# Load order, item order and the placing of steps in a streaming encoder trunk on eight cores

**Trace summary.** The page is one execution under the profiler, slowest core; times in us unless marked ns, Lnnn a source line. Parts: engine busy times, 40 slices in busy tenths (PEclk is TensorE's granted clock), DMA queues, the critical chain, the costliest instruction groups (busy, mean ns, idle before and its releaser), DMA issues.

```text
span 497.6 us, 9995 instructions; the slowest of 8 cores (493.0 to 497.6 us)
## 1 busy us (share of the span) xinstructions
PE 481.1 (97%) x3835; PEld 449.4 (90%) x3835; DVE 236.3 (47%) x832; ACT 169.1 (34%) x479; POOL 94.1 (19%) x295
## 2 busy tenths in 40 slices
PE   7999899799989999999999999999999999999997
PEld 7795599676679999999999999999899999999997
DVE  0734899796732245555552003533424555561004
ACT  2522435223452332222331115564344333331222
POOL 3030056501000322222220001340021222120000
PEclk9999999999999999999999999999999999999999
DMA  8992008943004988788878758999589999999971
GB/s 207 321 312 95 0 2 259 306 198 126 3 1 156 307 274 272 260 253 261 261 233 283 253 178 275 279 348 313 190 264 314 308 321 313 326 290 310 332 258 50
DMA packets 20534, 115.88 MB, mean 233 GB/s; under 512 B 3956, under 2 KB 4836, under 8 KB 9606
## 3 DMA queue, kind: packets, MB, share of 16 engines
q1 hardware_dynamic: 19846, 113.74, 70.8%
q0 software_dynamic: 496, 1.46, 0.7%
q10 hardware_dynamic: 144, 0.03, 0.0%
HBM read 113.42 MB, written 1.81 MB: 232 GB/s over the span
## 4 chain that ended last, share of the span: by engine, by line
PE 85%; DVE 6%; DMA 5%; ACT 1%; SPq 1%; issue 1%; POOL 0%; ACTq 0%; DVEq 0%; POOLq 0%
PE psum L946 29%; PE psum L968 11%; PE psum L1075 11%; PE psum L969 10%; DMA ring<-in_weights 3%; PE psum L1059 3%; PE psum L1060 2%; PE psum L656 2%; DMA xk<-in_xk 2%; PE psum L671 2%; DVE bias_s L1477 1%; PE psum L666 1%; PE psum L817 1%; PE psum L747 1%; PE psum L778 1%; PE psum L676 1%
## 5 line engine op out<-in xcount | busy, mean ns | idle before, releaser
L946 PE MATMUL psum<-xg,ring 128*128 128x148 f32 (+1 forms) x832 | 105.6, 289 | 0.0
L946 PEld LDWEIGHTS psum<-xg,ring 128*128 128x128 f32 x832 | 104.8, 190 | 0.4 <-ACT xg L1266 0.3
L968 PE MATMUL psum<-ring,xg 128*84 128x128 f32 x416 | 79.9, 274 | 0.0
L969 PE MATMUL psum<-xg,ring 128*128 128x84 f32 x416 | 72.8, 256 | 0.0
L969 PEld LDWEIGHTS psum<-xg,ring 128*128 128x128 f32 x416 | 62.8, 191 | 0.0
L1075 PE MATMUL psum<-hidden,ring 128*128 128x146 f32 (+1 forms) x440 | 54.1, 285 | 0.0
L1075 PEld LDWEIGHTS psum<-hidden,ring 128*128 128x128 f32 x440 | 53.9, 190 | 0.0
L1721 DVE TENSOR_TENSOR conv_in<-psum,inv 128x132 f32<-128x132 f32 (+1 forms) x88 | 22.8, 259 | 61.2 <-PE psum L946 32.9
L1345 ACT ACTIVATE silu<-conv 128x148 f32<-128x148 f32 (+1 forms) x44 | 13.2, 300 | 106.5 <-DVE conv L1731 106.5
L968 PEld LDWEIGHTS psum<-ring,xg 128*84 128x84 f32 x416 | 48.0, 155 | 0.0
L1880 POOL COPY conv_in<-past 128x2 f32<-128x2 f32 x88 | 18.0, 205 | 127.1 <-DVE conv_in L1722 127.0
(11 more groups left out here) (326 smaller groups left out, 783.1 us busy)
## 6 DMA issues: line engine op xcount, KB each, us to landing
ring<-in_weights SPq DMA_DIRECT2D x84, 1024.0 KB, 7.0
ring<-in_weights SPq DMA_DIRECT2D x16, 896.0 KB, 6.1
xk<-in_xk SPq DMA_DIRECT2D x4, 528.0 KB, 11.6
ring<-in_weights SPq DMA_DIRECT2D x4, 512.0 KB, 14.0
key_b<-in_key SPq DMA_DIRECT2D x1, 1024.0 KB, 10.6
val_b<-in_val SPq DMA_DIRECT2D x1, 1024.0 KB, 13.1
x<-in_x SPq DMA_DIRECT2D x2, 296.0 KB, 12.8
ring<-in_weights SPq DMA_DIRECT2D x1, 544.0 KB, 10.0
```

What stands on the lines that cost most here:

```text
L946: last = pe.matmul(bank(key, width), w_of[k], x_of(k), start=(k == 0), stop=(k == n - 1))
L968: rows = pe.matmul(token_bank(odd), x_of(k), w[:, k, P:2 * P], start=(k == 0), stop=(k == KC - 1))
L969: last = pe.matmul(bank(even, tokens(even)), w[:, k, 0:P], x_of(k), start=(k == 0), stop=(k == KC - 1))
```

**Timings so far.**

- median of 3 runs: 497.47 us (497.39 to 500.36)
- profiled execution, its own time: 499.38 us
- its span, slowest core: 497.6 us (cores 493.0 to 497.6)
- TensorE matmul busy: 481.1 us, 97%
- VectorE, ScalarE, GpSimd busy: 236.3, 169.1, 94.1 us
- TensorE busy 38 to 70, 70 to 93, 93 to 104 us: 30.08 of 32, 19.93 of 23, 10.45 of 11 us
- VectorE busy in the same stretches: 22.88, 21.59, 8.75 us
- TensorE busy 104 to 120, 120 to 143, 143 to 154 us: 14.97 of 16, 22.61 of 23, 8.99 of 11 us
- DMA share 40 to 60, 60 to 80, 80 to 100 us: 0.11, 0.20, 0.98
- granted TensorE clock: 1.00 in every stretch (2.4 GHz)

**Task.**

```python
def sparse_attend(q, qi, wi, q_pos, k, v, ki, k_sel):
    s = jnp.einsum('bqhd,bkd->bqhk', qi, ki) * (IDX_DIM ** -0.5)
    score = jnp.einsum('bqhk,bqh->bqk', jax.nn.relu(s), wi * (N_IDX_HEADS ** -0.5))
    score = jnp.where(admissible[None], score, NEG_INF)
    _, idx = lax.top_k(score, k_sel)          # 128 keys (prompt) or 256 (sample)
    kg, vg = gather(k, idx), gather(v, idx)
    logits = jnp.einsum('bqgrd,bqkgd->bqgrk', qg, kg) * (HEAD_DIM ** -0.5)
    p = jax.nn.softmax(jnp.where(valid, logits, NEG_INF), axis=-1)
    return jnp.einsum('bqgrk,bqkgd->bqgrd', p, vg)

def gmlp_mixer(h, w_in, v_g, w_s, b_s, w_out):
    z = jax.nn.gelu(h @ w_in)
    u, v = z[..., :D_GM], rms_norm(z[..., D_GM:], v_g)
    mixed = jnp.einsum('gts,bnsgd->bntgd', w_s * tril, v) + b_s
    return (u * mixed) @ w_out, v

# every layer: x += mixer(rmsnorm(x)); x += convffn(rmsnorm(x)); x += sigmoid(rmsnorm(x) W_g) * (p W_p)
```

**Change tried.** Six things are moved; nothing is computed that was not computed before.

1. Loads: the value weights (unit 10) change places with the last query weights (unit 9), which now come after the caches, the embeddings and the convolution's weights.
2. `ORDER`: some projections and search steps change places.
3. The extra rows "x" come ahead of the sample rows "s", with other PSUM banks, and one late embedding stands ahead of the last weighing.
4. ScalarE's exponential of an item is issued two items ahead, after the copy of the turned probabilities.
5. The statistics of `mix1` follow block 1 of `gv`, not block 0.
6. The first two value turns stand inside the last pair of `gu` (`between`), and their copies one step earlier.

```diff
-ORDER += [("step", 1), ("head", 4), ("head", 5), ("so", 0), ("step", 2), ("head", 6), ("head", 7), ("k", 3), ("step", 3), ("rk", 0)]
-ORDER += [("q", 0), ("step", 4), ("sk", 0), ("rk", 1), ("q", 1), ("step", 5), ("q", 2), ("rq", 0), ("q", 3), ("step", 6)]
-ORDER += [("q", 4), ("bk", 0), ("rq", 1), ("step", 7), ("q", 5), ("bk", 1), ("q", 6), ("step", 8), ("rq", 2), ("q", 7), ("begin v", 0)]
-ORDER += [("step", 9), ("rq", 3), ("v", 0), ("begin v", 1), ("step", 10), ("sq", 0), ("v", 1), ("step", 11), ("begin v", 2)]
-ORDER += [("step", 12), ("logits", 0), ("v", 2), ("step", 13), ("begin v", 3), ("logits", 1), ("v", 3), ("step", 14)]
+ORDER += [("step", 1), ("head", 4), ("head", 5), ("so", 0), ("k", 3), ("step", 2), ("head", 6), ("head", 7), ("rk", 0), ("q", 0)]
+ORDER += [("step", 3), ("sk", 0), ("rk", 1), ("q", 1), ("step", 4), ("q", 2), ("rq", 0), ("step", 5), ("q", 3), ("step", 6)]
+ORDER += [("q", 4), ("rq", 1), ("bk", 0), ("step", 7), ("q", 5), ("bk", 1), ("q", 6), ("step", 8), ("rq", 2), ("q", 7), ("begin v", 0)]
+ORDER += [("step", 9), ("rq", 3), ("v", 0), ("step", 10), ("begin v", 1), ("v", 1), ("sq", 0), ("step", 11), ("begin v", 2)]
+ORDER += [("v", 2), ("step", 12), ("logits", 0), ("begin v", 3), ("step", 13), ("v", 3), ("logits", 1), ("step", 14)]
...
-ITEMS = [("h", h) for h in range(H)] + [("s", 0), ("x", 0)]
+ITEMS = [("h", h) for h in range(H)] + [("x", 0), ("s", 0)]
...
-SCORE_BANKS = [(_FREE[i % 3],) for i in range(H - 1)] + [(7,), (0, 1, 2), (7,)]
+SCORE_BANKS = [(_FREE[i % 3],) for i in range(H)] + [(7,), (0, 1, 2)]
...
-OUT_BANKS = [(6 - i % 2,) for i in range(H - 1)] + [(6,), (0,), (5,)]
+OUT_BANKS = [(6 - i % 2,) for i in range(H - 1)] + [(6,), (7,), (0,)]
...
-            for u in (6, 7, 8, 9):
+            for u in (6, 7, 8, 10):
                 load(u)
             sp.dma_start(key_b[:, :, 0:PAST], key_in).then_inc(s_cache, 16)
             sp.dma_start(val_b[:, 0:8, :], val_in).then_inc(s_cache, 16)
             for l, src in enumerate((p0_in, p1_in)):
                 sp.dma_start(emb[l][:, :, :], src).then_inc(s_emb, 16)
-            load(10)
             sp.dma_start(convw[:, :, :, :], convw_in).then_inc(s_conv_w, 16)
             sp.dma_start(past[:, :, :, :], past_in).then_inc(s_conv_w, 16)
+            load(9)
...
-                if i > SAMPLE:
-                    pe.wait_ge(pt_taken, n_pt_taken[SAMPLE])
...
                 if i + 3 < NI:
                     scores(i + 3)
+                if i == NI:
+                    embed(LATE[0]).then_inc(late_proj, 1)
                 if i:
                     weigh(i - 1)
-            embed(LATE[0]).then_inc(late_proj, 1)
-            turn_rows("s")
             turn_rows("x")
             embed(LATE[1]).then_inc(late_proj, 1)
+            turn_rows("s")
...
-            pe.wait_ge(rows_taken, n_rows_taken["x"])
+            pe.wait_ge(rows_taken, n_rows_taken["s"])
...
-                        if n == 0:
+                        if n == 1:
                             stats("mix1", T0)
                     for n in range(0, KC, 2):
                         dense_pair(("gu", n), ("gu", n + 1), UNIT["gu", n // 2], lambda k: xg1[:, k, :],
-                                   operand("gu") if n == 0 else None)
+                                   operand("gu") if n == 0 else None,
+                                   (lambda k: turn_values(k - 5) if k in (5, 6) else None) if n == 6 else None)
...
-                            for m in range(4):
-                                turn_values(m)
-                                if m == 1:
-                                    turn_waiting()
+                            turn_values(2)
+                            turn_values(3)
+                            turn_waiting()
...
             for i in range(NI):
-                if 1 < i + 1 < NI:
-                    exponential(i + 1)
                 act.wait_ge(pt_ready, n_pt_ready[i])
...
                 last.then_inc(pt_taken, 1)
+                if i + 2 < NI:
+                    exponential(i + 2)
...
+                        if n == 6:
+                            take_values(0)
+                            take_values(1)
                         if n % 2 == 0:
                             copy_tokens(("gu", n + 1))
-                        if n == 7:
-                            take_values(0)
-                            take_values(1)
...
-            place_rows("s")
             place_rows("x")
+            place_rows("s")
```

More of the change, by code:

```diff
@@ L412, in bass_hybrid_step @@
         out_taken, n_out_taken = sem("out_taken"), counts(range(H))
-        rows_taken, n_rows_taken = sem("rows_taken"), counts(["s", "x"])
-        rows_copied, n_rows_copied = sem("rows_copied"), counts(["s", "x"])
-        rows_turned, n_rows_turned = sem("rows_turned"), counts(["s", "x"])
+        rows_taken, n_rows_taken = sem("rows_taken"), counts(["x", "s"])
+        rows_copied, n_rows_copied = sem("rows_copied"), counts(["x", "s"])
+        rows_turned, n_rows_turned = sem("rows_turned"), counts(["x", "s"])
         late_proj, n_late_proj = sem("late_proj"), counts(LATE)
@@ L713, in project @@
                     pe.wait_ge(sum0, 1)
-                    for c, squares in enumerate((square_sum[:, 0:P], sum_s[:, :], sum_x[:, :])):
+                    for c, squares in enumerate((square_sum[:, 0:P], sum_x[:, :], sum_s[:, :])):
                         last = pe.matmul(psum[:, b, COLS * c:COLS * c + COLS], squares, ones[:, 0:COLS], start=True, stop=True)
@@ L957, in turn_waiting, with dense_pair @@
                     pe.transpose(bank(key, n), token_buffer(key), ident[0:n, 0:n]).then_inc(token_turned, 1)
-            def dense_pair(even, odd, u, x_of, ready=None):
+            def dense_pair(even, odd, u, x_of, ready=None, between=None):
                 for key in (even, odd):
@@ L971, in dense_pair @@
                         turn_waiting()
+                    if between:
+                        between(k)
                 rows.then_inc(token_rows, 1)
@@ L1660, in _ @@
                     pieces[i]()
+            place_rows("x")
             place_rows("s")
-            place_rows("x")
             def inverse(norm, width):
```

**Outcome.** Faster: a run takes 0.68% less time than it did.

The changed kernel takes 495.66 us (median of 11 runs, the fastest 494.74) where the kernel before took 498.52 us (11 runs, 497.39 the fastest), 2.9 us more. One run of the changed kernel, at 579.12 us, fell in a slow state with four cores at a mean granted clock of 0.82 to 0.87, and the ratios here are of runs outside such a state: 0.9932, with a 95% interval of 0.9916 to 0.9949, faster by 0.7%. Between the means of these runs, 498.82 and 495.45 us, lie 3.4 us.

What follows compares the result with a forecast made beforehand. TensorE, busy 97% of the span, was taken as the bound, so only gaps between its matmuls could be won. 2.4 + 1.0 + 0.9 + 0.6 = 4.9, with a few tenths more 5.1 us: 492.4 us, range 489.3 to 495.8.

Steps and rivals of the forecast that it cites:

- the main cause: Value projection in the attention layer: its 2.4 us wait for late value weights goes once their load moves ahead.
- Search steps: Attention layer: three TensorE waits cost 2.3 us; moving other matmuls between the steps should recover about 1.
- Sample rows: Turns of the probabilities wait 1.9 us, mostly for sample rows; extra rows first hide most, 0.9 net.
- the sample rows' end: Just ahead of the output projection: the sample rows' last turn and copy have nothing behind them, leaving 0.9 net of 1.9.
- Value turns: The value turns wait 0.8 us; 0.6 of it was counted as gain.
- statistics and diagonals: The moved statistics and the diagonals: a few tenths of a microsecond gained, taking the sum from 4.9 to 5.1 us.
- The way to a slower kernel: Moved query weights land at 89.0, 3.3 us late, plus 1 us at sample rows: 499.4 us; no own chance given.

**Why the prediction was right in its direction, and which term failed.**

The forecast was 492.4 us, 5.1 less than the 497.47 then known, within 489.3 to 495.8. Measured were 495.66 against 498.52 us. The direction and the main cause held. The time lies only 0.14 us inside the slow end of the range, and the gain is within 1%, which had 0.46 against 0.50 for more: the size was too high. Of the miss of 3.3 us, 1.05 is the kernel before, which took that much more in the longer comparison; for the rest the gain itself was smaller than 5.1, and the terms below show where. That the time still fell into the range is partly luck: two terms came out 1.4 and 0.7 us short, and the loads and the statistics gave back some 0.6 that was not counted.

**The main cause: the value weights came late, on some cores.** They stood in one in-order queue behind the last query weights, which waited for a place in the ring until 73.4 us on the profiled core (core 7). TensorE then waited 2.40 us for them there, 2.87 on core 1, and next to nothing (0.14) on core 0. In the changed kernel they landed at 47.2 us, 43 us ahead of their use. The forecast took 2.4 us off. With the load order changed alone the stretch from the indexer's first matmul to the output projection became 99.5 us on every core, from 99.86 to 104.01: 2.7 us off the profiled core, and the kernel's time fell to 0.9943 of the kernel before (0.9919 to 0.9966), which is not to be told apart from the 0.9932 of the whole change. The term was right for the profiled core. What it left out is that the wait differs from core to core: core 1 lost 2.87 us to the wait and 1.4 more behind it, where its granted clock was 0.50 (its way from the value projection to the output projection was 62.41 us, 60.98 on core 7, which waited 2.40 at a full clock).

**Search steps, 1.0 us counted: the step that failed.** The forecast read three waits of TensorE for VectorE's count, 2.3 us, and took other matmuls between the steps to recover about 1. With the old order of projections and steps put back into the changed kernel the same stretch fell from 99.40 to 98.95 us: the new order costs 0.45 us. The forecast had the reason in hand, VectorE busy 21.6 of the 23 us from 70 to 93, and used it only as a discount. But the three waits lie outside those 23 us (TensorE's timeline of the kernel before: start, us, what, idle before):

```profile
56.93 0.22 PE L753 MATMUL psum<-enough_b,sum_rows_b 128*128 128x96 bf16 x1 [0.20 <-DVE enough_b L1483]
...
60.10 0.22 PE L753 MATMUL psum<-enough_b,sum_rows_b 128*128 128x96 bf16 x1 [1.06 <-DVE enough_b L1483]
...
106.64 0.22 PE L753 MATMUL psum<-enough_b,sum_rows_b 128*128 128x96 bf16 x1 [1.03 <-DVE enough_b L1483]
```

The new order did remove the two long ones, and 0.5 us more ahead of the queries' sums of squares, but it made others inside those 23 us. The key projection moved ahead of the third step let that step start 2.4 us later on TensorE and the fifth 3.9 us later, counted from the indexer's first matmul; VectorE sat idle for each from the third to the fifth (its timeline of the changed kernel):

```profile
61.39 0.16 DVE L1493 TENSOR_TENSOR guess<-psum,steps_f 128x1 int32<-128x1 f32 x1 [1.16 <-PE psum L753]
...
65.59 0.16 DVE L1493 TENSOR_TENSOR guess<-psum,steps_f 128x1 int32<-128x1 f32 x1 [0.91 <-PE psum L753]
...
70.84 0.16 DVE L1493 TENSOR_TENSOR guess<-psum,steps_f 128x1 int32<-128x1 f32 x1 [0.83 <-PE psum L753]
```

Then it ran 4.3 to 4.5 us a step without a gap, and TensorE met it with a wait of 2.10 us at the seventh step and of 1.22 us for the diagonals, 0.67 before. The total wait at the steps is 2.3 us before and after. With each step counting only half the keys the changed kernel's stretch shrank by 2.07 us, with TensorE's work unchanged: here the chain of counts sets the pace. Of the 3.9 us by which the fifth step came late, 1.6 were left at the ninth and 0.45 at the end. That it is the key projection's new place which costs them is read from these waits; it was not put back alone.

The Trainium skill's page "Perfetto Trace Analysis", section Optimization Strategy, says that the most contended engine can change from one regime of a kernel to the next. This trace agrees: TensorE is the busier engine over the whole span (97%, VectorE 47%), VectorE from 70 to 93 us (21.59 of 23 us busy in the kernel before, TensorE 19.93).

**Sample rows, 0.9 us counted, 0.53 measured.** The changed kernel with the old order of steps put back and the kernel before with the load order alone differ up to the output projection only in the attention items, with ScalarE's exponentials and one embedding: 98.95 against 99.48 us. The turns' waits for VectorE fell from 1.9 to 0.4 us as forecast, and 0.5 for ScalarE went with them. The forecast price for the sample rows' end, an exposed copy ahead of the output projection, about 1 us, came out as 0.4 us; a wait that it did not see took 0.9, where the weighing of the last head waits for ScalarE, which now runs an exponential ahead of the copy that frees its PSUM bank.

**Value turns 0.6 us counted, 0.1 lost; statistics and diagonals a few tenths counted, 0.6 from the statistics alone.** From the gate of the first layer's embedding to the `gu` projection of the second 33.43 us became 32.80: 0.63 gained, with the 0.36 us gone that TensorE had waited for the moved statistics. Behind it, where the turns stand, 0.11 us was lost: two waits of 0.54 and 0.29 us for ScalarE's copies of the turned values became one of 1.04. ScalarE takes the third value only behind its last activation of `gu`, which waits for VectorE. For the diagonals nothing came: their wait rose from 0.7 to 1.2 us. The 0.5 us of the two together, against some 0.8 forecast, hides that they went opposite ways. Neither was run alone; both are read from where the time changed in the traces.

Sum for the profiled core: 2.66 (loads) + 0.53 (items) - 0.44 (order of steps) + 0.49 (second layer) = 3.24 us. That core's span fell by 4.6 us, of which 1.32 lie ahead of the indexer's first matmul and so of all that was moved; 3.3 us are left.

**The way to a slower kernel did not open.** The forecast's rival priced the moved query weights at the 15.6 us that the value weights had taken. Those had four loads of 2.3 MB and the query weights' own megabyte ahead of them, under way at once. The moved ones were issued at 70.8 us with no load under way ahead of them, landed 6.4 us later, at 77.2, and the seventh query block at 85.94 us waited for nothing.

One more thing the forecast did not see: the load order and the order of projections and steps are two remedies for one wait. With the old load order put back into the changed kernel, the stretch stayed at 99.39 to 99.74 us and no core waited for the value weights, since the new order of the projections lets the queue go on 1.3 us earlier and asks for the value weights 1.6 us later. Their gains do not add; the cheaper remedy, the load order, does alone.

**What to carry to other kernels.**

On several cores the slowest one sets the time, so a DMA wait is to be priced on every core's trace: the one in this case was near 0 on one core and 2.87 us plus a slower clock on another. Before moving matmuls to fill another engine's gaps, look at whether that engine has a serial chain without gaps in that stretch; in this case filling TensorE's gaps there made the steps start later, and the waits only changed places. When a change has two parts that act on one wait, run each alone before adding them up.

**What the runs showed of the hardware.**

On cores 1 and 2 of the kernel before, TensorE waits of 2.87 and 2.15 us were followed by 2 us at a granted clock of 0.50 (1.2 GHz), from 93 to 95 us; on core 7, with a wait of 2.40 us, the clock stayed at 1.00. So the length of the wait did not decide it here. In the changed kernel the wait of 2.1 us for VectorE did the same to core 2, at a mean of 0.57 from 78 to 82 us, and to core 3, 0.71, and not to core 7 (1.00). It cost those two cores only 0.18 us: the query block behind the wait took 3.63 us on core 2, 2.25 on core 7, but the 1.22 us that core 7 then waited for the diagonals are missing there. The Trainium skill's page "TensorE: Matmul & The Clock Gate", Part 1, gives 1.2 GHz as the level of an array that was idle and 2.4 GHz as the busy one; the granted clocks of 0.50 and 1.00 here agree with both levels.

In the kernel before, the same four megabytes asked for from the same point of the program on reached core 0 nearly in time and core 1 2.9 us late. A part is the issue: on the four cores that waited least (0.14 to 0.95 us) SyncE issued the value weights 24.4 us after the indexer's first matmul, on the others (1.8 to 2.9 us) 25.4 to 25.6, as the issue of the value cache took longer there (1.67 us on core 1, 0.59 on core 0). Why it did, and what else made those cores late, was not tried.
